# Taking out the unread TensorE products between the mix projection and the first expert

### Which function is being tuned?

```python
def reference(...):
    ...
    mixed = jax.nn.sigmoid(m_a) * y_a + jax.nn.sigmoid(m_b) * y_b
    x = x + mixed @ w_mix_out[l]
    x = x + memory_cross_attention(rms_norm(x, xattn_norm_g[l]), rms_norm(mem, mem_norm_g[l]),
                                   xattn_w_q[l], xattn_w_kv[l], xattn_w_o[l])
    x = x + moe_ffn(rms_norm(x, ffn_norm_g[l]), router_w[l], router_b[l],
                    w_gate_up[l], b_gate_up[l], w_down[l], b_down[l])
    return rms_norm(x, final_norm_g)

def memory_cross_attention(h, m, w_q, w_kv, w_o):
    ...                                             # 4 heads of 128
    s = jnp.einsum('bthd,bmhd->bhtm', q, k).astype(jnp.float32) * (XATTN_DH ** -0.5)
    p = jax.nn.softmax(s, axis=-1)
    o = jnp.einsum('bhtm,bmhd->bthd', p, v).reshape(bsz, seq, XATTN_HEADS * XATTN_DH)
    return (o.astype(h.dtype) @ w_o)

def moe_ffn(h, router_w, router_b, w_gu, b_gu, w_dn, b_dn):
    logits = (hf @ router_w + router_b).astype(jnp.float32)
    top_v, top_e = lax.top_k(logits, TOP_K)
    gates = jax.nn.softmax(top_v, axis=-1)
    ...
        gu = xb @ w_gu[e] + b_gu[e]                 # every chosen expert, on its tokens
        return clamped_swiglu(gu) @ w_dn[e] + b_dn[e]
```

### What does the change do?

It takes out the calls of `warm` from the wait after the mix projection to the first gather, seven groups with 6, 4, 4, 2, 3, 4 and 4 products (the two 4s of the softmax halves come from `WARM_STEP`). The warm products at the very start of the kernel, `warm(WARM_FIRST, zeros)` and `warm(2, zeros)`, stay. No wait, buffer or order of other work is touched.

```diff
-WARM_FIRST, WARM_STEP = 12, (4, 4)
+WARM_FIRST = 12
...
             pe.wait_ge(s["proj_taken"], N_XQ + 2)
-            warm(6, bank=0)
             turn_tile(2, 1)
...
             pe.wait_ge(s["ex_ok"], 9)
             for j in range(2):
-                warm(WARM_STEP[j], bank=2)
                 turned(8 + j)
...
-            warm(2, bank=2)
             pe.wait_ge(s["pv_ok"], 6)
             into_stream(N_XO, xoT, XH, 3)
...
             for t in range(TT):
                 if t:
-                    warm(3)
                     turn_tile(3, 1)
...
                 last.then_inc(s["lg_mm"], 1)
-            warm(4, bank=3)
             pe.wait_ge(s["lg_ok"], 1)
...
             pe.wait_ge(s["prep_ok"], 1)
-            warm(4, bank=3)
             gather(0)
             gate_up(0)
```

### What does the profiler show before the change?

One profiled execution on the slowest core, in us unless ns is written; L12 is line 12 of the kernel. 1 busy time (PEld: TensorE's weight loads), 2 busy tenths in 40 slices (PEclk: granted clock), 3 DMA queues, 4 the chain that ended last, 5 costly groups with the idle time before them and its releaser, 6 DMA issues.

```text
span 1509.2 us, 16742 instructions
## 1 busy us (share of the span) xinstructions
PE 1400.6 (93%) x7104; PEld 783.2 (52%) x7104; DVE 430.0 (28%) x857; ACT 212.3 (14%) x439; POOL 69.7 (5%) x69
## 2 busy tenths in 40 slices
PE   7999999999789999999999998998998988989986
PEld 6887978887678875433433333332332332333322
DVE  3554750232532223131322211221212122122213
ACT  3114212211331120000000000000000000000001
POOL 1212100003400000000000000000000000000000
PEclk9999999999999999999999999999999999999999
DMA  7353342345215908999999999999999999999994
GB/s 246 112 163 92 111 128 94 112 146 161 66 56 188 396 18 342 429 429 428 427 429 430 429 429 428 429 429 429 429 429 427 429 429 427 429 430 429 429 429 176
DMA packets 91884, 470.53 MB, mean 312 GB/s; under 512 B 8187, under 2 KB 63828, under 8 KB 67236
## 3 DMA queue, kind: packets, MB, share of 16 engines
q1 hardware_dynamic: 88500, 468.02, 76.2%
q0 software_dynamic: 656, 1.27, 0.3%
q10 hardware_dynamic: 2656, 0.19, 0.1%
HBM read 468.39 MB, written 1.05 MB: 311 GB/s over the span
## 4 chain that ended last, share of the span: by engine, by line
PE 56%; DMA 34%; DVE 6%; ACT 2%; issue 1%; DVEq 0%; ACTq 0%; SPq 0%
PE psum L472 55%; DMA early<-in_w_gate_up 20%; DMA ring<-in_w_gate_up 8%; DMA early<-in_w_down 5%; DVE early L1316 2%; PE psum L476 2%; DVE mb L1441 1%; DMA spare<-in_w_in 1%; ACT big L1025 1%; DVE small L1541 1%; ACT early L1025 0%; DMA early<-in_mem 0%; DVE early L1322 0%; DVE small L1319 0%; ACT stat L1025 0%
## 5 line engine op out<-in xcount | busy, mean ns | idle before, releaser
L472 PE MATMUL psum<-early,big 128*64 128x512 f32 (+1 forms) x2096 | 467.4, 590 | 39.6 <-DMA early<-in_w_down 19.8
L472 PEld LDWEIGHTS psum<-early,big 128*64 128x64 f32 (+1 forms) x2096 | 146.1, 138 | 323.8 <-issue 242.7
L472 PE MATMUL psum<-spare,ring 128*128 128x256 f32 x1088 | 257.5, 391 | 7.5 <-ACT early L1025 6.5
L472 PEld LDWEIGHTS psum<-spare,ring 128*128 128x128 f32 x1088 | 206.9, 195 | 38.4 <-ACT early L1025 7.0
L472 PE MATMUL psum<-ring,big 128*64 128x512 f32 (+1 forms) x864 | 194.7, 548 | 14.9 <-DMA ring<-in_w_gate_up 9.2
L1319 DVE TENSOR_SCALAR big<-psum 128x512 f32<-128x512 f32 x64 | 41.2, 686 | 479.5 <-PE psum L472 479.5
L1025 ACT ACTIVATE big<-psum 128x512 f32<-128x512 f32 x108 | 62.6, 596 | 774.9 <-PE psum L472 404.6
L1316 DVE TENSOR_TENSOR X<-X,psum 128x1024 f32<-128x1024 f32 (+1 forms) x72 | 80.8, 1159 | 235.8 <-PE psum L472 235.8
L472 PEld LDWEIGHTS psum<-ring,big 128*64 128x64 f32 (+1 forms) x864 | 81.8, 148 | 112.3 <-issue 77.7
L472 PE MATMUL psum<-big 128*128 128x128 f32 (+1 forms) x768 | 128.1, 395 | 1.4 <-ACT big L1025 1.4
L472 PEld LDWEIGHTS psum<-big 128*128 128x128 f32 (+1 forms) x768 | 83.7, 193 | 54.1 <-issue 52.5
(11 more groups left out here) (166 smaller groups left out, 715.9 us busy)
## 6 DMA issues: line engine op xcount, KB each, us to landing
early<-in_w_gate_up SPq DMA_DIRECT2D x86, 2048.0 KB, 38.8
early<-in_w_down SPq DMA_DIRECT2D x43, 2048.0 KB, 40.2
ring<-in_w_gate_up SPq DMA_DIRECT2D x32, 2048.0 KB, 39.1
ring<-in_w_in SPq DMA_DIRECT2D x34, 1024.0 KB, 5.0
spare<-in_w_down SPq DMA_DIRECT2D x11, 2048.0 KB, 39.1
ring<-in_w_down SPq DMA_DIRECT2D x10, 2048.0 KB, 40.2
spare<-in_w_gate_up SPq DMA_DIRECT2D x10, 2048.0 KB, 37.4
ring<-in_xattn_w_kv SPq DMA_DIRECT2D x4, 1024.0 KB, 5.2
```

The source lines that it names most:

```text
L472: return pe.matmul(out, lhsT, rhs, start=start, stop=stop)
```

### How fast was the old version?

| | |
|---|---|
| time, median of 3 runs | 1509.43 us (1506.98 to 1509.47) |
| the profiled execution | 1510.97 us, span 1509.2 us |
| TensorE (PE) busy | 1400.6 us, 93% |
| VectorE (DVE), ScalarE (ACT), GpSimd (POOL) busy | 430.0, 212.3, 69.7 us |
| moved by DMA | 470.53 MB, mean 312 GB/s |
| mean granted clock of TensorE | 0.99 |
| chain that ended last | PE 56%, DMA 34%, DVE 6%, ACT 2% |

### What happened to the run time?

New time over old: 1.0043, so close to no change.

The kernel without the products took 1516.36 us in the median (1514.56 to 1518.66, 6 runs) against 1508.51 us before (1504.84 to 1509.47, 6 runs in the same rounds): ratio 1.0043, with a 95% interval of 1.003 to 1.0057. By this ratio it is slower by 0.43% (6.5 us, interval 4.5 to 8.6 us); the two medians differ by 7.85 us, which lies in that interval. The profiled execution took 1517.29 us, its span is 1515.5 us, and the mean granted clock of TensorE fell from 0.99 to 0.98.

What follows compares the result with a forecast made beforehand. The prediction took the expert weights' stream, released by the first expert's start, to set the span. Savings of 1.7 + 0.2 = 1.9 us gave 1509.4 - 1.9 = 1507.5 us, 8 in 10 between 1505.3 and 1512.5.

Steps and rivals of the forecast that it cites:

- the start of expert 0 sets the end: Expert weights' stream: every microsecond the first expert starts earlier reaches the end; from slice 17 it moves 427 to 430 GB/s.
- one group stands on the path: Attention, products at 543.27 ahead of the second softmax half's transposes: they delay these to 545.00, so removal saves 1.7 us.
- the other groups stand in waits: Mix projection to first gather: four of seven groups fill waits; those around ranking and first gather may delay 0.1 us each.
- the forecast of a full clock: New TensorE gaps, 511.9 to 515.4 and some 3.5 us before the first heads: under 4 us, so full clock expected.
- The way to the other side: One or both gaps trip the clock, costing 4 to 7 us against 1.9 gained, about 1513 us; chance of slower 0.17.

### Why was the prediction wrong?

The prediction said 1507.5 us, 1.9 us less than before; the kernel took 1516.36 us against 1508.51 (ratio 1.0043). The main cause of the slowdown is TensorE's granted clock. Without the unread products it falls to half three times between the mix projection and expert 0, and useful matmuls on the path run at half speed. The three pieces around the falls changed by +2.88, -0.29 and +5.63 us, 8.2 us in sum in one trace of each kernel, and the medians differ by 7.85 us.

Point by point:

- That the start of expert 0 sets the end was right. From its first product to the end of the span it took 927.0 us before and 925.5 us after, and between 925.3 and 926.6 us in the six further variants, at 426 to 431 GB/s in the full slices. The weights' stream stood still from about 581 to 587 us before and from about 584 to 595 us after: what the chain loses, the stream loses.
- That one group stands on the path and costs 1.7 us was right. With only those four products of the second softmax half taken out, the piece from the first heads to the output projection fell from 8.46 to 6.73 us. No gain in the time is shown: 1508.08 us against 1509.23, ratio 0.9988 with an interval from 0.9974 to 1.0003. In the profiled execution a fall of the clock in the router cost 1.59 us of it.
- That the other groups stand in waits, and cost nothing or 0.1 us each, agrees with the traces. In the kernel after, the gather started 1.47 us after the ranks' result was read, against 1.61 us.
- The step that failed is the forecast of a full clock: the new idle spells are a little shorter than the 4 us after which the clock fell early in the kernel, so it stays at full speed. The traces show two falls right at spells of 3.48 and 3.63 us. One event shows that such an idle spell is long enough, not that a shorter one is safe. With the six products of the mix stage put back, the first fall was gone and the projection after it took 7.17 us instead of 10.09.
- The trace of the kernel before already spoke against this step, at another place. At about 212 us TensorE was idle for 2.51 us, and the clock went to half right behind the spell and stayed there to about 219.5 us. The 64 small products behind the spell took 1.91 us; in a trace in which the clock stayed full there (the one with only the mix stage's products back) they took 1.20 us. The kernel before, timeline and windows (stretch, length, busy time of PE, PEld, DVE, ACT and POOL with their records, then granted clock, DMA share, GB/s):

```profile
212.64 1.91 PE L472 MATMUL psum<-mb,early 32*32 32x32 f32 x64 [2.51 <-DVE mb L1445]
...
212.00:216.00 4.00, 3.36 (x68) 3.03 (x69) 0.58 (x1) 1.18 (x2) 2.84 (x5) 0.59 0.03 9
```

- The same step looked for long idle spells only, and so missed the dearest fall. The clock fell at about 571 us, in the router, where the idle spell just ahead was 1.15 us; the work there is transposes and products of 32 columns. It stayed half for 17 us: the second logits took 3.62 us instead of 1.97, the ranks 2.34 instead of 1.28, the gather 6.76 instead of 3.92. With only the three groups of the router taken out, the piece from the router's last transposes to expert 0 took 19.43 us instead of 13.94 and the kernel 1514.05 us against 1509.17 (ratio 1.0030, 1.0016 to 1.0044). With them put back and the four groups ahead of them left out, it took 13.94 us again, in spite of two falls ahead of it.
- The way to the other side was named, a fall of the clock with 1513 us and a chance of 0.17 for slower. Its mechanism was right. Its size was too small, 4 to 7 us against the 9.9 us that follow from the 8.2 us lost and the 1.7 us saved, as it counted two falls and not the third, and its chance was too low.

A rival was that one fall brings on the next. It is refuted: with the first mended the other two were there still; with the router's products in place its fall was gone, although the first two were there; and with only the router's products out its fall came with none between the mix projection and it.

What stays open is how large a single fall is in the typical run, and how often it comes. The fall at the first heads cost 1.4 us in the kernel after and 2.6 us with only the attention's three groups out. Without the last two groups alone, one profiled execution lost 2.3 us in the router, while the medians, 1509.2 and 1509.17 us, are the same, with an interval wide enough for such a loss (0.9991 to 1.0017). That it is the narrow products which let the clock fall in the router is not shown: no run changed their width.

### What carries over to other kernels?

Before taking out products that nobody reads, ask of each group two things: is it on the path, and what does TensorE do around it without it. A group can fill a wait exactly and still be worth time by keeping the clock at full speed for the matmuls behind it: the router's three groups together were worth 4.9 us here. The group that costs on the path and the groups that hold the clock were different ones, and a stretch between two fixed instructions shows either where the total time hides it. And before a spell is called safe, look for every fall of the clock in the trace at hand, not for one: here a shorter spell with a fall behind it stood 300 us ahead of the change.

### What did the runs show of the hardware that was not expected?

- The granted clock can fall while TensorE is mostly busy. In the kernel with only the four products of the second softmax half out, it was busy for all of 567 to 569 us when the clock went to half near the end of that time, and for 0.45 of the microsecond before; the work was 32-column products, with an unread product just begun. Busy time on the page is no proof that the clock will be held.
- Idle spells of TensorE of 3.47 to 3.63 us were each followed or met by a fall in the eight traces, eight of eight. Six stand between the mix projection and the first heads: two in the kernel after, one with the mix stage's products back, two with the router's back, one with only the attention's out. The other two stand in earlier stages, 3.55 us ahead of 366 us with the router's products back and 3.61 us ahead of 38 us with only the last two groups out. The spells of 1.90 us ahead of the first heads, with the products there, were not.
- Shorter spells went either way. The one of 2.5 us at about 212 us stands in all eight traces; the clock was half within 0.8 us of its end in five, and stayed full in three. In the kernel before, 3.30 us of idleness ahead of 385.02 brought no fall, while a fall came within half a microsecond of the end of 3.18 us ahead of 393.21.
- What comes just before does not decide alone. The kernel before and the one with only the second softmax half's products out have the same instructions from the start of the output projection to the end of the second logits, in the same 22.13 us (549.90 to 572.03, and 546.47 to 568.60). The clock stayed full in the first and fell at the end of it in the second. The Trainium skill, in TensorE: Matmul & The Clock Gate, section What's actually happening, says that the window of the monitor behind the clock runs freely and does not start anew with the kernel. The two traces are in keeping with it, as the same work met it at another moment, but they do not show it: the work further back differs too.
- An unread product can turn into a cost when the clock has already fallen: the same eight records that took 1.97 us at full clock took 3.54 us at half, and held up the ranks by 1.5 us.
- The clock stayed at half for very different times in the kernel after, from about 543 to 547 us around the heads and from about 571 to 588 us in the router. There it came back within the first dense matmuls of the projection and the heads; in the router it came back only near the end of the gather.
